# Twelve unread transposes of the unit matrix behind the first context down products of each layer

**Profile.** One profiled execution on the slowest core, in us unless ns is written; L12 is line 12 of the kernel. 1 busy time (PEld: TensorE's weight loads), 2 busy tenths in 40 slices (PEclk: granted clock), 3 DMA queues, 4 the chain that ended last, 5 costly groups with the idle time before them and its releaser, 6 DMA issues.

```text
span 2032.8 us, 35631 instructions
## 1 busy us (share of the span) xinstructions
PE 1935.8 (95%) x14938; PEld 1083.7 (53%) x14938; DVE 523.4 (26%) x1209; ACT 413.6 (20%) x917; POOL 161.0 (8%) x140
## 2 busy tenths in 40 slices
PE   5999999998999999999989999999989999999997
PEld 3756677883344434343465657778734343444442
DVE  1266124433011111111132932253511111101013
ACT  2231233222010101010132224232311010101112
POOL 0000001100101010101000000020010111111110
PEclk8999998998999999999999999989899999999998
DMA  8313112337999999999953122215579999999995
GB/s 318 104 59 109 54 71 87 134 157 311 362 367 396 399 397 399 396 399 396 403 199 127 44 95 70 83 55 208 207 300 378 397 401 396 399 393 401 392 406 220
DMA packets 119772, 532.94 MB, mean 262 GB/s; under 512 B 13328, under 2 KB 46224, under 8 KB 70288
## 3 DMA queue, kind: packets, MB, share of 16 engines
q1 hardware_dynamic: 103440, 498.65, 61.7%
q0 software_dynamic: 11712, 22.29, 5.0%
q10 hardware_dynamic: 4544, 10.91, 1.4%
HBM read 506.48 MB, written 25.33 MB: 262 GB/s over the span
## 4 chain that ended last, share of the span: by engine, by line
PE 87%; DMA 5%; DVE 3%; ACT 2%; issue 2%; SPq 1%; DVEq 0%; POOL 0%; ACTq 0%; POOLq 0%
PE wide L1359 21%; PE narrow L1393 11%; PE wide L1370 10%; PE wide L878 9%; PE wide L888 8%; PE wide L1171 7%; PE wide L1410 5%; PE turned L815 2%; DMA ring<-w_mod 2%; DMA ring<-w_down 2%; PE wide L855 2%; PE wide L1381 1%; PE wide L1007 1%; PE narrow L780 1%; PE turned L1344 1%
## 5 line engine op out<-in xcount | busy, mean ns | idle before, releaser
L1359 PE MATMUL wide<-ring,ht 128*64 128x512 f32 x2048 | 451.9, 600 | 2.6 <-DVE ht L2410 2.6
L1359 PEld LDWEIGHTS wide<-ring,ht 128*64 128x64 f32 x2048 | 148.7, 138 | 291.0 <-issue 288.0
L1393 PE MATMUL narrow<-ring,ht 128*64 128x512 f32 x1024 | 235.1, 602 | 1.5 <-issue 1.5
L1370 PE MATMUL wide<-ring,ht 128*32 128x256 f32 x3840 | 219.6, 381 | 0.0
L2402 DVE TENSOR_TENSOR ht<-ht,wide 128x512 f32<-128x512 f32 (+1 forms) x62 | 34.7, 559 | 657.1 <-ACT ht L1915 450.8
L878 PE MATMUL wide<-ht,stream 128*128 128x128 f32 (+1 forms) x640 | 175.3, 435 | 0.0
L1370 PEld LDWEIGHTS wide<-ring,ht 128*32 128x32 f32 x3840 | 119.0, 110 | 101.1 <-issue 29.4
L888 PE MATMUL wide<-stream,ht 128*128 128x256 f32 (+1 forms) x800 | 157.8, 359 | 0.0
L1915 ACT ACTIVATE ht<-wide 128x512 f32<-128x512 f32 x32 | 19.1, 597 | 651.4 <-PE wide L1359 651.4
L888 PEld LDWEIGHTS wide<-stream,ht 128*128 128x128 f32 x800 | 139.5, 191 | 16.7 <-issue 0.8
L2622 POOL DMA_INDIRECT moe_sums<-ht x60 | 93.3, 1554 | 633.5 <-DVE ht L2422 566.1
(11 more groups left out here) (323 smaller groups left out, 1607.1 us busy)
## 6 DMA issues: line engine op xcount, KB each, us to landing
ring<-w_gate SPq DMA_DIRECT2D x128, 1024.0 KB, 10.5
ring<-w_up SPq DMA_DIRECT2D x128, 1024.0 KB, 12.6
ring<-w_down SPq DMA_DIRECT2D x128, 1024.0 KB, 15.3
stream<-w_mod SPq DMA_DIRECT2D x38, 1024.0 KB, 5.4
stream<-w_in SPq DMA_DIRECT2D x20, 1024.0 KB, 7.1
ring<-w_mod SPq DMA_DIRECT2D x10, 1024.0 KB, 20.2
stream<-w_out SPq DMA_DIRECT2D x6, 1024.0 KB, 6.6
moe_sums<-x ACTq DMA_DIRECT2D x10, 512.0 KB, 7.7
```

Source lines behind the costliest of these rows:

```text
L1359: ins = mm(psW[h * 64:(h + 1) * 64, 0, w * HALFW:(w + 1) * HALFW], xT[:, k, 0:CAPS], gate_up(k, w)[:, h * HALFW:(h + 1) * HALFW], start=(k ...
L1370: ins = mm(psW[q * STRIP:(q + 1) * STRIP, 1, w * QW:(w + 1) * QW], xT[:, k, CAPS:SLOTS], gate_up(k, w)[:, q * QW:(q + 1) * QW], start=(k = ...
L1393: ins = mm(psN[c * 64:(c + 1) * 64, 0, :], hmT[:, j, h_ * 64:(h_ + 1) * 64], ring[:, KD + k // 2, k % 2, c * HALFW:(c + 1) * HALFW], start ...
```

**Starting point.**

| what | value |
|---|---|
| median of 3 runs | 2034.86 us |
| lowest, highest run | 2028.84, 2036.74 us |
| the profiled execution, its own time | 2034.4 us |
| span in its trace | 2032.8 us |
| granted clock of TensorE, mean | 0.973 |
| TensorE busy | 1935.8 us, 95% of the span |
| chain that ended last | TensorE 87%, DMA 5%, VectorE 3%, ScalarE 2%, issue 2% |

**Computes.**

```python
def expert_choice_ffn(h, router, w_gate, w_up, w_down):
    bsz, n, d = h.shape
    cap = EC_CAPACITY * n // N_EXPERTS          # 64 latent rows, 16 context rows
    aff = jax.nn.softmax((h @ router).astype(F32), axis=-1)
    gate, idx = lax.top_k(jnp.swapaxes(aff, 1, 2), cap)

    def per_request(hb, gb, ib):
        xe = hb[ib]
        a = jnp.einsum('ecd,edf->ecf', xe, w_gate)
        b = jnp.einsum('ecd,edf->ecf', xe, w_up)
        ye = jnp.einsum('ecf,efd->ecd', jax.nn.silu(a) * b, w_down) * gb[..., None].astype(hb.dtype)
        return jnp.zeros_like(hb).at[ib.reshape(-1)].add(ye.reshape(-1, d))

    return jax.vmap(per_request)(h, gate, idx)
...
        x = x + g2 * expert_choice_ffn(h2, lw['router'], lw['w_gate'], lw['w_up'], lw['w_down'])
```

**Patch.** Behind the last down product of the first expert's context rows, TensorE transposes the unit matrix twelve times, into the columns 256 to 511 of the same bank (two places of 128 columns, in turn). Nobody reads these columns. The signal that the down products are done is given by the last of the twelve. This happens once in each of the two layers.

```diff
+BRIDGE = 12
...
                     for q in range(4):
                         ins = mm(bank(N, "dn0")[q * STRIP:(q + 1) * STRIP, 0:QW], hmpT[:, j, q_ * STRIP:(q_ + 1) * STRIP], ring[:, KD + k // 2, k % 2, q * QW:(q + 1) * QW],
                                  start=(k == 0), stop=(k == KF - 1))
+                for j in range(BRIDGE):
+                    at = QW + j % 2 * P
+                    ins = nc.tensor.transpose(bank(N, "dn0")[:, at:at + P], ident, ident)
                 N.finish(ins)
```

**Forecast.** It took TensorE and its inputs to bound the kernel where the change acts; 3.3 us for transposes, less 0.8 us of each 1.6 us given back, left 1.6 us: 2036.2 us predicted, 2030 to 2040 us for 8 times in 10.

**Outcome.** Run time stayed within half a per cent, up by 0.30%.

| | before | with the twelve transposes |
|---|---|---|
| median of 14 runs each | 2033.59 us | 2039.12 us |
| lowest to highest | 2025.55 to 2036.74 us | 2034.80 to 2045.50 us |
| ratio, 95% interval | 1 | 1.0030 (1.0019 to 1.0041) |
| the profiled execution, span | 2034.4, 2032.8 us | 2036.59, 2035.0 us |
| granted clock of TensorE, mean | 0.973 | 0.977 |

The change costs about 5.5 us, 0.3%, though the mean clock rose. Lines of the kernel after are numbered four higher behind the transposes, which are L1285: the turning of rows is L1348, gate and up L1363, down L1397. Experts are counted from 0: the first expert of a layer is expert 0, and expert 2 is the third.

The account below looks back on a forecast made before the run.

Parts of the forecast that it names:

- main sum: Both layers: 3.3 us paid for the transposes, 0.8 us of each 1.6 us given back by the clock, 1.6 us remain.
- on TensorE's path, outside any wait: After layer 1's last down products: rows already there, so twelve transposes push turning, gate and up back, about 1.6 us a layer.
- 1.6 us for twelve: Cost of the transposes in each layer, from eight of 128 columns taking 1.09 us; 3.3 us in both layers.
- the clock falls as before and returns at the same moment: Gate and up products, called likelier: starting 1.6 us later, they spend less at half speed, giving back 0.8 us a layer.
- The failed step: Behind the last down products: the transposes only push the turning and the gate and up products back, 1.6 us a layer.
- The strongest slower case: Gate and up products: the clock's return is pushed back with them, nothing is given back; 2038.2 us, 3.3 us above before.

**Why the prediction came out as it did.**

The forecast was no change beyond 0.5%, at 2036.2 us, with 2030 to 2040 us likely; its main sum, 1.6 us above the 2034.86 us of before, gives 2036.5. The time was 2039.12 us, ratio 1.0030 (1.0019 to 1.0041): inside the range and inside 0.5%, but slower by 5.5 us than the 2033.59 us of before, where 1.6 us were worked out. That it fell into the range is luck in part: the range, 10 us, is about as wide as the scatter of the runs, and the sum did not hold the reason.

The main cause is that the rows of expert 2, the third expert of a layer, come later. GpSimd fetches them from memory only when the adds of the first expert's results have landed. When the fetch no longer waits for these adds, the kernel with the twelve transposes takes 2030.64 us and the one without 2032.65 us, so the transposes cost nothing that can be measured; with the fetch behind the adds they cost 5.5 us in one comparison and 3.2 us in the other. In the traces TensorE loses 8.5 and 8.1 us over both layers to the late rows with the transposes, and 5.8, 5.6 and 3.2 us without: 3.4 us more in the mean.

- The prediction put the transposes on TensorE's path, outside any wait. That was right: the rows of the first expert were there, and nothing hid the work. Its 1.6 us for twelve was right at full clock: they took 1.53 us, and the way from the last down product of the first expert's context rows to the first expert's end grew by 1.3 us where the clock was full throughout (27.7 against 26.5 us). At half clock they took 2.35 and 2.82 us.
- It held that the clock falls as before and returns at the same moment, and gave back 0.8 us a layer for that. That was wrong: the transposes had the half clock in place of the gate and up products, in layer 2 all of it and in layer 1 a part, or it did not come at all. These took 13.95 us in three of four layers and 15.65 us in the fourth; without the change they took 16.4 to 16.8 us in five layers of six. Not all of this is the transposes' doing: in the five layers, of all traces, in which TensorE did not wait for the last down weights, gate and up took 13.95 us with the transposes (two) and without (three). So more came back in gate and up than was put in, but it was paid with slower transposes: from the last down product to the end of the first expert the mean is 28.7 us with the change and without (four and six layers).
- The failed step is the one that took all behind the gate and up products as a mere shift. Between the first expert's last product and expert 2 lies a race: adds land, then rows are asked for, while the weights of expert 2 begin to be asked for 15.9 us behind that product. In layer 2 of the kernel before, a fetch asked for at 15.1 us took 5.2 us and arrived in time; with the transposes it was asked for at 16.1 us and took 9.76 us, TensorE stood for 4.52 us, its granted clock fell (0.50 from 1531 to 1536 us), and sixteen steps of down products took 5.97 us instead of 3.65. A wait of 4.06 us for these rows stood in the chain of layer 1 of the kernel before already, and with it the sign that this place has no slack.
- The strongest slower case, 2038.2 us by a late return of the clock, came close to the measured time with the wrong mechanism.

Why the rows come later is not the transposes' work. With 24 empty steps in each layer in their place the kernel took 2039.31 us, ratio 1.0038 (1.0018 to 1.0057), and layer 2 lost 4.82 us to late rows, where three traces without them lose 0, 0.13 and 0. What moves with the steps is a load of the program over DMA, 0.02 MB: with the transposes it falls 9 us behind the first expert's last product in layer 2, among the adds, and without them at 13 us, at the end of the adds. With the transposes in place and 208 empty steps more at the start, which bring it back to 13.3 us, layer 2 lost 1.51 us, more than the 0 to 0.5 us expected. Over 18 layers of nine traces the rows were asked for at 15.6 to 16.2 us where the load fell among the adds and at 15.1 to 15.6 us where it did not, and the second of the adds took 11.2 against 10.5 us to land. That the place of the load goes with the lateness is thereby shown; by what path one load holds the adds up for half a microsecond, and that it is TensorE's program and no other's, is inferred from what moved it.

Two things stay open. The traces give 3.4 us of the 5.5 us; the rest is within what executions of one kernel differ by (11 us between lowest and highest). And part of the 1.0038 with empty steps is their own time, by estimate about 1.6 us a layer: 0.69 us of late start, read in layer 2, and 29.6 us in place of 28.7 us in the mean from the last down product to the first expert's end.

**What to carry to other kernels.**

Before costing an addition on an engine's path, look past the stage for the next place where two transfers race with almost no slack; half a microsecond there can outweigh the whole sum at the place of the change. An instruction can cost more than its time: here 24 more in a layer moved a load of the program from the end of the adds into their midst. So put in empty steps of the same number, as a control and with their own time counted, before crediting or blaming the work itself. Take the race out (here: ask for the rows before the adds) before tuning anything ahead of it.

**What the runs showed of the hardware that was not expected.**

- The granted clock fell to half with work under way: in layer 2 with the transposes it was 0.50 from 1476 to 1479 us while TensorE had been at work without a gap since 1474.74 us, behind a wait of 2.16 us, and 1.00 from 1480 us on, through a wait of 1.3 us.
- An empty semaphore step on TensorE took about 92 ns when many followed each other (3.5 us for 38), so 24 of them are not free.
- One program load of 0.02 MB goes with adds that take 11.2 us instead of 10.5 us to land, and where it did TensorE waited 3.0 to 4.5 us for the rows that are asked for after them.
